# Gated layers of a decoder step: sample states filtered once a layer, and VectorE's sums and first combining step in another order

### What does this kernel compute?

```python
def conv_ffn(h, buf, w_up, dw, dwb, w_down):          # D_MODEL 1024, D_FF 2816, FFN_CONV_W 3
    u = h @ w_up
    full = jnp.concatenate([buf.astype(u.dtype), u], axis=1)
    gt, val = jnp.split(causal_dwconv(full, dw) + dwb, 2, axis=-1)
    return (jax.nn.silu(gt) * val) @ w_down, full[:, -(FFN_CONV_W - 1):]
...
    zero_ff = jnp.zeros((bp, FFN_CONV_W - 1, 2 * D_FF), xp.dtype)
    fp, fbp = conv_ffn(rmsnorm(xp, g_ffn[l]), zero_ff, ffn_w_up[l], ffn_dw[l], ffn_dwb[l], ffn_w_down[l])
    fs, fbs = conv_ffn(rmsnorm(xs, g_ffn[l]), state_ffn_conv[l], ffn_w_up[l], ffn_dw[l], ffn_dwb[l], ffn_w_down[l])
    xp, xs = xp + fp, xs + fs
```

### Which lines change?

The states of all 44 rows are loaded once a layer and filtered by three VectorE operations (`state_taps`) into `sc`; each row then takes one small addition in place of two small multiply-adds. Both taps of a row run back to back (`taps`). An up product now has its first three weight sums at its head, `combine`'s first step comes directly behind the value taps, and the fourth sum, `gated` and `gated_lo` follow later. In `down`, the first `xadd` comes behind both gate taps, where before it came between them. Every call passes `head` true and `more` false.

```diff
-    return 12 * q + {"gate_taps": 4, "gate_last": 5, "val_taps": 9, "val_last": 10, "product": 11, "low": 12}[step]
+    return 10 * q + {"gate_taps": 3, "gate_last": 4, "val_taps": 7, "val_last": 8, "product": 9, "low": 10}[step]
...
-                def states(s):
-                    load(ff["stf"][:, s % 2, :], (stf0, stf1)[l][:, s, :], ss("ld_stf"))
-                states(0)
+                load(stf[:, :, :, :], (stf0, stf1)[l].rearrange("p s (q t n) -> p (s q) t n", q=4, t=2), ss("ld_stf"))
...
-                def tap(q, v, n):
-                    stt(row[:, 0:T], ub[:, v, n:n + T], prm[:, a:a + 1], row[:, 0:T], ALU.mult, ALU.add, ss("f_conv"))
-                    if n:
-                        dve.wait_ge(*of_layer(l, "f_conv", at + 2))
-                    stt(row[:, T:N], ff["stf"][:, (q // 2) % 2, p:p + 8], prm[:, a:a + 1], row[:, T:N],
-                        ALU.mult, ALU.add, ss("f_conv"))
+                def state_taps():
+                    taps = prm[:, pcol:pcol + 16 * SEC].rearrange("p (r t) -> p r t", t=4)
+                    dve.wait_ge(*of_layer(l, "ld_stf", 16))
+                    for n in range(2):
+                        tt_(ff["sc"][:, :, :] if n == 0 else stf[:, :, 1, :], stf[:, :, n, :],
+                            taps[:, :, n:n + 1].broadcast_to((P, 2 * FC, NS)), ALU.mult, ss("f_sc"))
+                    dve.wait_ge(*of_layer(l, "f_sc", 2))
+                    tt_(ff["sc"][:, :, :], ff["sc"][:, :, :], stf[:, :, 1, :], ALU.add, ss("f_sc"))
+                def taps(q, v):
+                    for n in range(2):
+                        if n:
+                            dve.wait_ge(*of_layer(l, "f_conv", at + 1))
+                        stt(row[:, 0:T], ub[:, v, n:n + T], prm[:, a + n:a + n + 1], row[:, 0:T], ALU.mult, ALU.add,
+                            ss("f_conv"))
+                    tt_(row[:, T:N], row[:, T:N], ff["sc"][:, 2 * q + v, :], ALU.add, ss("f_conv"))
+                    copy(ff["ftl"][:, s % 2, p:p + 10], ub[:, v, T:T + 10], ss("f_conv"))
...
+                def first_sums(q):
+                    sum_of(u3, u2, u3, ALU.add)
+                    sum_of(u2, u0, u2, ALU.subtract)
+                    sum_of(u0, u3, u0, ALU.subtract)
+                def combine(q, c, more):
                     tt_(v1, part(3), g0, ALU.add, ss("up_ev"))
-                    if between is not None:
-                        gated_lo(between)
+                    dve.wait_ge(*low_done(l, f + 4))
+                    dve.wait_ge(*of_layer(l, "s_sum", 4 * n + 3))
+                    sum_of(units[1], units[1], units[0], ALU.subtract)
+                    if c is not None:
+                        gated(c)
                     tt_(v0, part(0), halved(rst, 0), ALU.mult, ss("up_ev"))
+                    if c is not None:
+                        gated_lo(c)
...
-                def up(q, c):
-                    sum_of(u3, u2, u3, ALU.add)
-                    sum_of(u2, u0, u2, ALU.subtract)
-                        tap(c, 0, 0)
-                        tap(c, 0, 1)
-                    sum_of(u0, u3, u0, ALU.subtract)
-                        tap(c, 1, 0)
-                        tap(c, 1, 1)
-                    sum_of(u1, u1, u0, ALU.subtract)
-                        gated(c)
-                    combine(q, c)
+                def up(q, c, head, more):
+                    if head:
+                        first_sums(q)
+                    if c is not None:
+                        taps(c, 0)
+                        taps(c, 1)
+                    combine(q, c, more)
                 def down(i, c):
-                    tap(c, 0, 0)
+                    taps(c, 0)
                     xadd(i, 0)
-                    tap(c, 0, 1)
                     xadd(i, 1)
-                    tap(c, 1, 0)
+                    taps(c, 1)
                     xadd(i, 2)
-                    tap(c, 1, 1)
                     xadd(i, 3)
...
                 sums_lo(1)
+                state_taps()
                 evacuate(0, 1)
```

More of the change, by code:

```diff
@@ L253, in build @@
         ff, ff_end = layout([("Th", [P, 3, KH, NH], F32R), ("Tl", [P, 3, KH, NH], F32R), ("s2", [P, 2, N]),
-                             ("s1", [P, 2, N]), ("s0", [P, N]), ("stf", [P, 2, 64]), ("ftl", [P, 2, 40]),
+                             ("s1", [P, 2, N]), ("s0", [P, N]), ("sc", [P, 2 * FC, NS]), ("ftl", [P, 2, 40]),
                              ("ub", [P, 2, N + 2])], con_at + 4 * C_TRI + 16)
@@ L258, in build @@
                                 ("accf", [P, N])], where["Th"])
+        stf, _ = place("stf", [P, 2 * FC, 2, NS], F32, where["s0"])
         row_at = {1: (where["s1"], where["s1"] + 4 * N), 2: (where["s2"], where["s2"] + 4 * N),
@@ L349, in build @@
             "b_hi": NB, "b_lo": NB, "b_used": NB, "s_sum": 80, "up_copy": 2 * 20, "up_ev": 8 * 20, "f_x": 8 * SEC, "q_d": 6 * SEC,
-            "f_conv": 12 * FC, "f_act": 4 * FC,
-            **{f"ld_u{u}": 16 * 31 for u in range(4)}, "f_st": 16 * SEC, "ld_stf": 16 * SEC,
+            "f_conv": 10 * FC, "f_sc": 3, "f_act": 4 * FC,
+            **{f"ld_u{u}": 16 * 31 for u in range(4)}, "f_st": 16 * SEC, "ld_stf": 16,
             "t_dve": 8 * KH, "t_act": 5 * KH,
@@ L567, in ffn @@
                         up(2 * i, after_up, 2 * i - 1)
-                    states(i)
                     down(i - 1, after_up, 2 * i)
@@ L571, in ffn @@
                 up(20, after_up, 19)
-                states(10)
                 up(21, after_up, 20)
@@ new lines, in taps @@
+                def taps(q, v):
+                    row, s = rows[slot_of(q)][v], q // 2
+                    a, at, p = pcol + 8 * q + 4 * v, 10 * q + 4 * v, 20 * (q % 2) + 10 * v
+                    dve.wait_ge(*of_layer(l, "f_act", 4 * q + v + 1))
+                    for n in range(2):
[3 more added lines that the diff above has]
+                            ss("f_conv"))
+                    if q == 0 and v == 0:
+                        dve.wait_ge(*of_layer(l, "f_sc", 3))
+                    tt_(row[:, T:N], row[:, T:N], ff["sc"][:, 2 * q + v, :], ALU.add, ss("f_conv"))
+                    if s >= 2:
+                        dve.wait_ge(*of_layer(l, "f_st", 16 * (s - 1)))
+                    copy(ff["ftl"][:, s % 2, p:p + 10], ub[:, v, T:T + 10], ss("f_conv"))
@@ L2334, in gated_lo, with sum_of @@
                         rows_r[slot_of(q)][0].bitcast(F32), ALU.subtract, ss("f_conv"))
-                def combine(q, between=None):
+                def sum_of(out, a, b, op):
+                    tt_(out, a, b, op, ss("s_sum"))
+                def first_sums(q):
+                    n, f, landed = q - 2, up_block(q), 16 * up_job(q) + 16
+                    u0, u1, u2, u3 = units
+                    dve.wait_ge(*of_layer(l, "ld_u2", landed))
+                    dve.wait_ge(*low_done(l, f + 1))
+                    sum_of(u3, u2, u3, ALU.add)
+                    dve.wait_ge(*of_layer(l, "s_sum", 4 * n + 1))
+                    sum_of(u2, u0, u2, ALU.subtract)
+                    dve.wait_ge(*of_layer(l, "s_sum", 4 * n + 2))
+                    sum_of(u0, u3, u0, ALU.subtract)
+                def combine(q, c, more):
                     n, f = q - 2, up_block(q)
@@ L2357, in combine @@
                     tt_(ubr[0], ubr[0], rst, ALU.mult, ss("up_ev"))
+                    if more:
+                        first_sums(q + 1)
                     dve.wait_ge(*of_layer(l, "up_ev", 8 * n + UP_EV.index("u2") + 1))
@@ L2371, in xadd @@
                     tt_(xc, ps[:, 4 * (m % 2):4 * (m % 2) + 4, 0:NQ], xc, ALU.add, ss("f_x"))
-                def sum_of(out, a, b, op):
-                    tt_(out, a, b, op, ss("s_sum"))
-                def up(q, c):
[L2379 to L2382, removed]
-                    sum_of(u3, u2, u3, ALU.add)
-                    dve.wait_ge(*of_layer(l, "s_sum", 4 * n + 1))
-                    sum_of(u2, u0, u2, ALU.subtract)
-                    if c is not None:
-                        tap(c, 0, 0)
-                        tap(c, 0, 1)
-                    dve.wait_ge(*of_layer(l, "s_sum", 4 * n + 2))
-                    sum_of(u0, u3, u0, ALU.subtract)
-                    if c is not None:
-                        tap(c, 1, 0)
-                        tap(c, 1, 1)
-                    dve.wait_ge(*low_done(l, f + 4))
-                    dve.wait_ge(*of_layer(l, "s_sum", 4 * n + 3))
-                    sum_of(u1, u1, u0, ALU.subtract)
-                    if c is not None:
-                        gated(c)
-                    combine(q, c)
+                def up(q, c, head, more):
+                    if head:
+                        first_sums(q)
+                    if c is not None:
+                        taps(c, 0)
+                        taps(c, 1)
+                    combine(q, c, more)
                 def down(i, c):
-                    tap(c, 0, 0)
+                    taps(c, 0)
                     xadd(i, 0)
-                    tap(c, 0, 1)
```

(15 more changed lines are left out.)

### What did one profiled run look like?

The page is one execution under the profiler, slowest core; times in us unless marked ns, Lnnn a source line. Parts: engine busy times, 40 slices in busy tenths (PEclk is TensorE's granted clock), DMA queues, the critical chain, the costliest instruction groups (busy, mean ns, idle before and its releaser), DMA issues.

```text
span 3297.0 us, 51205 instructions
## 1 busy us (share of the span) xinstructions
PE 3118.3 (95%) x21134; PEld 2877.5 (87%) x21134; DVE 2219.5 (67%) x3259; ACT 1056.1 (32%) x1605; POOL 912.1 (28%) x544
## 2 busy tenths in 40 slices
PE   7999998799999899999999999799999899999998
PEld 7888887699579899999999887599679899999997
DVE  5655776552446877767777999651445967776778
ACT  4766222310122433333334222420132433333333
POOL 2111121132013344444442000123003344434442
PEclk9999998899999999999999999899999999999999
DMA  3111445313601111111112000011701111111112
GB/s 136 39 51 53 142 148 172 124 71 118 246 13 53 34 50 57 48 42 51 57 43 64 33 33 20 33 71 65 306 7 50 40 53 40 61 45 53 40 53 78
DMA packets 109178, 238.56 MB, mean 72 GB/s; under 512 B 24042, under 2 KB 31850, under 8 KB 107122
## 3 DMA queue, kind: packets, MB, share of 16 engines
q1 hardware_dynamic: 98962, 222.19, 19.3%
q10 hardware_dynamic: 9984, 13.09, 1.2%
HBM read 218.65 MB, written 17.32 MB: 72 GB/s over the span
## 4 chain that ended last, share of the span: by engine, by line
PE 68%; DVE 23%; issue 5%; ACT 2%; DMA 1%; SPq 0%; DVEq 0%; PEldq 0%; ACTq 0%; PEld 0%
PE ps L671 28%; PE ps L1187 13%; PE ps L1109 8%; DVE row L1821 6%; PE ps L1114 4%; DVE ub L1817 4%; DVE ca L1821 3%; PE ps L1066 2%; PE ps L987 2%; PE ps L975 2%; PE ps L1043 2%; DVE row L1817 1%; PE ps L774 1%; PE ps L804 1%; DVE wraw L1817 1%
## 5 line engine op out<-in xcount | busy, mean ns | idle before, releaser
L621 POOL TENSOR_TENSOR Wh<-wraw,Wh 128x512 fp32r<-128x512 f32 x240 | 409.5, 1710 | 553.2 <-ACT Wh L1317 553.1
L608 POOL CAST Wh<-wraw 128x1024 fp32r<-128x1024 f32 x86 | 93.1, 1083 | 1541.4 <-PE ps L671 1162.4
L1817 DVE TENSOR_TENSOR X<-ps,X 128x1032 f32<-128x1032 f32 (+1 forms) x216 | 247.9, 1148 | 243.9 <-PE ps L671 157.9
L671 PE MATMUL ps<-Hh,Wh 128*128 128x344 f32 x1632 | 369.7, 335 | 42.6 <-DVE Hl L1817 17.9
L671 PE MATMUL ps<-Hl,Wh 128*128 128x344 f32 x1632 | 352.2, 325 | 0.0
L671 PE MATMUL ps<-Hh,Wl 128*128 128x344 f32 x1632 | 349.6, 323 | 0.0
L671 PEld LDWEIGHTS ps<-Hh,Wh 128*128 128x128 f32 x1632 | 279.0, 192 | 69.9 <-issue 33.2
L1317 ACT ACTIVATE Wh<-wraw 128x512 fp32r<-128x512 f32 (+1 forms) x254 | 165.1, 651 | 393.6 <-PE ps L1187 139.5
L1187 PE MATMUL ps<-rowr,Wh 128*128 128x258 f32 x2016 | 290.8, 283 | 0.1
L671 PEld LDWEIGHTS ps<-Hl,Wh 128*128 128x128 f32 x1632 | 281.3, 192 | 0.0
L671 PEld LDWEIGHTS ps<-Hh,Wl 128*128 128x128 f32 x1632 | 277.6, 191 | 0.0
(11 more groups left out here) (308 smaller groups left out, 6338.9 us busy)
## 6 DMA issues: line engine op xcount, KB each, us to landing
wraw<-in_wts SPq DMA_DIRECT2D x248, 256.0 KB, 2.8
wraw<-in_wts SPq DMA_DIRECT2D x100, 512.0 KB, 3.5
cc<-in_cmk SPq DMA_DIRECT2D x16, 1024.0 KB, 10.0
cc<-in_cmv SPq DMA_DIRECT2D x16, 1024.0 KB, 10.5
pg<-in_ck SPq DMA_DIRECT2D x48, 256.0 KB, 2.8
pg<-in_cv SPq DMA_DIRECT2D x48, 256.0 KB, 2.8
mwa<-in_memw SPq DMA_DIRECT2D x16, 512.0 KB, 8.2
mwb<-in_memw SPq DMA_DIRECT2D x16, 512.0 KB, 8.3
```

What stands on the lines that cost most here:

```text
L608: pool.tensor_copy(Wh[:, j, :], wraw[:, j, :]).then_inc(w_hi, 1)
L621: pool.tensor_tensor(blk[:, HW:2 * HW], units[u], blk[:, 0:HW].bitcast(F32), ALU.subtract).then_inc(ss("b_lo"), 1)
L671: ins = mm(o, w[:, wcol[0], wcol[1]:wcol[1] + P], r, start=first and a == 0, stop=last and a == 2)
L1817: ins = dve.tensor_tensor(out, a, b, op)
```

### How fast was the old version?

| | before |
|---|---|
| median of 3 runs | 3296.41 us (3295.12 to 3296.57) |
| profiled execution: its own time, span | 3298.8 us, 3297.0 us |
| TensorE busy, mean granted clock | 3118.3 us (95%), 0.979 |
| VectorE busy | 2219.5 us (67%) |
| ScalarE, GpSimd busy | 1056.1 us (32%), 912.1 us (28%) |
| 1,024-column taps (L1821), 176 of them | 248.9 us, mean 1414 ns |
| TensorE's block (L1109) waiting for VectorE's `ub`, 1050 to 1750 us | 21.1 us, 12 times, longest 4.5 us |
| the down product's weight load (L1187) waiting for X there | 2.6 us, 10 times, longest 0.3 us |

### What was expected?

The prediction took TensorE to bound the gated layers. Its terms, -33 + 15 + 27 + 3, made about 12 us more: 3308 us, likely between 3287 and 3322.

### What happened to the run time?

The edit hardly moved the run time (+0.21%).

The changed kernel took 3304.56 us (median of 10 runs, 3297.84 to 3306.74) against 3295.99 us before (10 runs): 8.6 us more, ratio 1.0021 with a 95% interval of 1.0012 to 1.0030.

The account below looks back on a forecast made before the run.

Parts of the forecast that it names:

- The wait before block f+5 vanishes: Even up product: TensorE's 1.52 us wait for combine's first step should vanish, some 11 products a layer, two layers: about 33 us gained.
- Three sums at the head delay the gate row, ScalarE's copy and the split of block f+3: Up product: the gate row ends about 0.7 us later, with the copy and split behind it; charged 22 times, 15 us.
- A tap more ahead of the first addition to X: Down product: the addition behind both gate taps lengthens an existing 0.24 us wait; 1.35 us charged 20 times, 27 us.
- The state filter at each layer's head costs 1 to 2 us: Each layer's head, where VectorE is packed: 1 to 2 us lost each, 3 us in the sum.
- four small steps: Even up product: four small state steps also leave the path to combine's first step; no separate price given.
- The way out that the prediction named: Copy not later, first addition to X earlier: most of the 33 us stays, about 3280 us; faster by over 0.2%: 0.22.

### Why was the prediction right?

The main cause of the 8.6 us is the down product's order. With the first addition to X behind both gate taps, TensorE waits for it in all 20 down products (1.6 us each); with that order alone put back the kernel took 3267.4 us, 37.2 us less than the changed kernel and 28.6 us less than the kernel before. The second cause is the third weight sum at the head of the up product, worth 11.7 us when it alone is put back (3292.8 us). Without these two reorderings the rest of the change takes 41.4 us off the kernel before (3254.6 us); the two of them give 50.0 us back. Where blocks are named below, a block's length is the distance from its first matmul to that of the next block.

- *The wait before block f+5 vanishes.* The prediction said so, since the gated product (1.22 us) and one sum leave the path to combine's first step, and priced it at 33 us. It vanished; the blocks show 38.7 us, 1.66 us and 0.10 us of the block behind it, 22 times. The term was some 6 us too small: its price was the idle time of one row, 1.52 us.
- *Three sums at the head delay the gate row, ScalarE's copy and the split of block f+3.* Charged with 0.7 us, 22 times, 15 us. The blocks show about 0.7 us in most products, 1.06 us in three of the four that end the layers and 1.45 us in one other, 16.6 us. With the third sum alone put back behind the gate taps the time fell to 3292.8 us and these waits went.
- *A tap more ahead of the first addition to X.* Charged with 1.35 us, 20 times, 27 us. Down product 1 took 1.56 us longer, 31.3 us. The wait was the right one to look at; that the price came near is in part luck, as is told below.
- *The state filter at each layer's head costs 1 to 2 us.* This term was wrong: it cost nothing. The first up product keeps its distance to the kernel before (9.41 us early before the head, 9.44 us behind it in layer 0; 6.05 and 6.08 us in layer 1). The three operations take 0.51, 0.51 and 0.53 us, and VectorE had idled 1.23 us there for a row of ScalarE's.

The sum was +12 us and became +8.6; gain and losses were each too small by a tenth to a sixth, and the head's 3 us were not there. These errors go both ways, and that the sum came out closer than the gain did is luck.

The price of the tap is luck too, in part. These rows are from the kernel before, VectorE's start of a down product:

```profile
2814.76 1.28 DVE L1821 SCALAR_TENSOR_TENSOR row<-ub,prm,row 128x1024 f32<-128x1024 f32 x1
2815.96 1.26 DVE L1821 SCALAR_TENSOR_TENSOR row<-stf,prm,row 128x8 f32<-128x8 f32 x1
2817.14 1.22 DVE L1817 TENSOR_TENSOR X<-ps,X 128x1032 f32<-128x1032 f32 x1
```

A state step as long as a tap stood ahead of the first addition to X, and the change takes it away. The prediction charged the second tap (1.35 us) without taking this step (1.26 us) off; with both, little of the charge is left. What made the wait grow by 1.56 us all the same are two things that it had not priced, by the means over the 20 down products. The second tap took 2.20 us where the first took 1.27, beside a split on GpSimd, so the addition began 3.58 us behind the first tap's start, where it had begun after 2.38. And VectorE came to the first tap later, 2.74 us behind the down product's first matmul in place of 2.36. Together that is the 1.6 us.

What the prediction did not see either is that the states' handling is worth 12.7 us by itself (3283.3 us with it alone); half of that lies in the down product, where the addition then begins so early that the wait for it is gone. It had counted four small steps as a minor part of the up product's path; in the kernel before these 128x8 steps took 725 ns each on average in layer 0, and the small additions that replace them 432 ns, half as many of them.

The way out that the prediction named, an earlier addition to X because VectorE arrives with less behind it, did not come about in the changed kernel: VectorE still enters the down product behind combine's last steps, which follow the end of TensorE's last half product.

### What carries over to other kernels?

A step that TensorE waits for by a quarter of a microsecond is a path without slack: before other work is put ahead of it, price that work times the count, take off what the same change removes from that path, and look at what will run beside it (here the second tap took 2.20 us beside a GpSimd split, 1.27 us without). An order that does no harm in one loop (both taps back to back in the up product, where nobody waits between them) can be the wrong one in the next, where the work between the taps is what frees PSUM banks. When a change with several parts moves the time little, take its parts back one at a time: here parts worth 41 us and parts that cost 50 us had met in one kernel.

### What did the hardware show that was not expected?

The length of VectorE's small state steps was set by GpSimd. In the kernel before, 86 of the 176 state steps on 8 columns took 1.2 us or more, the shortest 0.21 us, and every one of the 86 ended within 0.1 us of the end of a GpSimd operation. One GpSimd split in the even up product and one VectorE step, from the two engines' timelines of the kernel before:

```profile
2801.76 2.27 POOL L621 TENSOR_TENSOR Wh<-wraw,Wh 128x512 fp32r<-128x512 f32 x1
2802.80 1.25 DVE L1821 SCALAR_TENSOR_TENSOR row<-stf,prm,row 128x8 f32<-128x8 f32 x1
```

Both end at 2804.03 to 2804.05. The split, 1.28 us long when it runs by itself, took 2.27 us: it in turn had begun during a tap that ran until 2802.87. In the same trace none of the 192 additions to X of 1,032 columns, which read one operand from PSUM, was lengthened, though 59 of them ran beside a GpSimd operation for over 0.8 us: they took 1.217 to 1.234 us. The Trainium skill, page "SBUF — State Buffer", section "SBUF: two separate sides", says that VectorE and GpSimd share one pair of ports to SBUF, which an instruction holds for its whole length, on VectorE's side among other cases when it has two inputs in SBUF and GpSimd's operation reads SBUF. The trace agrees, with the 86 steps on one side and the 192 additions on the other. It bears on the order, too. With the down product's order put back alone, an addition to X stands behind each tap: a waiting split ran beside the addition (2800.35 to 2802.53, while the addition ran from 2801.30), and the next tap kept its 1.27 us. In the changed kernel, with both gate taps back to back, the split ran into the second of them (2809.57 to 2811.74, while the taps ran from 2809.32 to 2812.83), and the two took 3.51 us where elsewhere in the same trace two took 2.59.
